# The recurrence of a fused two-block kernel: carrying earlier chunks in running states instead of score blocks

## What was changed

What crosses chunks goes through three running states of 128 x 128 for each head. ScalarE forms `eg` for the last three chunks only and `kb` for the first three, and VectorE's two products shrink to 384 columns; `k0` and `q3` are gone. TensorE transposes the three blocks of decayed keys to tokens (`pe_decayed_keys`, bank ab(2)), ScalarE copies them to SBUF (`act_decayed_keys`), TensorE multiplies each with v of its chunk (`pe_states`, the same bank), and VectorE chains them: the first is copied, each next one is the state before times the chunk's decay plus the new product (`dve_state`). `pe_attend` multiplies states with `qf`, three products of 128 columns. In heads 1 to 7 the transposes stand right behind the vtok transposes, and the state products where `pe_across` was; in head 0 the transposes stand where `pe_across` was, and the state products behind level 3.

```diff
@@ class Head
-        self.cross = m.big[:, 15 * TILE:15 * TILE + 768]
-        self.k0, self.q3 = (m.big[:, 16 * TILE + 256 + n * P:16 * TILE + 256 + (n + 1) * P] for n in range(2))
+        self.kbt = m.big[:, 15 * TILE:15 * TILE + 3 * P]
+        self.states = [m.big[:, 15 * TILE + n * P:15 * TILE + (n + 1) * P] for n in range(3, 6)]
@@ def pe_attend(m, t, i):
-    t.wait_ge(*m.A.at("hgrn", "cross", i))
+    t.wait_ge(*m.V.at("hgrn", "state", i, 2))
...
-    for c, a, b in ((0, 0, 384), (1, 384, 640), (2, 640, 768)):
-        ins = t.op.matmul(bank[:, (c + 1) * P:(c + 1) * P + b - a], x.vtok[:, c * P:(c + 1) * P], x.cross[:, a:b], start=False,
-                          stop=c == 2, skip_group_check=True)
+    for c in range(1, TB):
+        ins = t.op.matmul(bank[:, c * P:(c + 1) * P], x.states[c - 1], x.qf[:, c * P:(c + 1) * P], start=False,
+                          stop=c == TB - 1, skip_group_check=True)
@@ def pe_finish(m, t, i):
-        t.wait_ge(*m.A.at("hgrn", "cross", i))
+        t.wait_ge(*m.A.at("hgrn", "head_rstd", i - 1))
@@ pe_across is gone
+def pe_decayed_keys(m, t, i):
+    t.wait_ge(*m.V.at("hgrn", "decayed", i))
+    if i:
+        t.wait_ge(*m.V.at("hgrn", "state", i - 1, 2))
+    else:
+        t.wait_ge(*m.V.at("hgrn", "f", 1))
+    pe_to_tokens(m, t, ("hgrn", "decayed_keys", i), m.ab(2), Head(m, i).kb, TB - 1)
+
+def pe_states(m, t, i):
+    x = Head(m, i)
+    t.wait_ge(*m.A.at("hgrn", "vtok", i))
+    t.wait_ge(*m.A.at("hgrn", "decayed_keys", i))
+    for c in range(TB - 1):
+        sl = slice(c * P, (c + 1) * P)
+        ins = t.op.matmul(m.ab(2, P, c * P), x.kbt[:, sl], x.vtok[:, sl], start=c == 0, stop=c == TB - 2,
+                          skip_group_check=True)
+    ins.then_inc(*m.T.mark("hgrn", "states", i))
@@ def pe_head(m, t, i):
     pe_to_tokens(m, t, ("hgrn", "vtok", i), m.gb(2), x.vt, TB)
+    if i:
+        pe_decayed_keys(m, t, i)
     if i == 0:
...
-        pe_across(m, t, i)
+        pe_decayed_keys(m, t, i)
         v_tile((0,))
         pe_level(m, t, i, 3)
+        pe_states(m, t, i)
         v_tile((1,))
...
-    pe_across(m, t, i)
+    pe_states(m, t, i)
@@ def act_decayed_keys, called behind the vtok copy (head 0: behind act_log and one high_to)
+    s.wait_ge(*m.T.at("hgrn", "decayed_keys", i))
+    s.op.activation(Head(m, i).kbt, m.ab(2, 3 * P), ACT.Copy).then_inc(*m.A.mark("hgrn", "decayed_keys", i))
@@ def act_head(m, s, i):
-        s.wait_ge(*m.T.at("hgrn", "cross", i - 1))
+        s.wait_ge(*m.V.at("hgrn", "state", i - 1, 2))
-    s.op.activation(x.eg, x.cum, ACT.Exp).then_inc(*m.A.mark("hgrn", "eg", i))
+    s.op.activation(x.eg[:, P:], x.cum[:, P:], ACT.Exp).then_inc(*m.A.mark("hgrn", "eg", i))
-    for c in range(TB):
+    for c in range(TB - 1):
...
-    s.wait_ge(*m.T.at("hgrn", "cross", i))
-    s.op.activation(x.cross, m.ab(1, 768), ACT.Copy).then_inc(*m.A.mark("hgrn", "cross", i))
@@ def dve_across(m, v, i): the products on three chunks; k0 and q3 gone
-    v.op.tensor_tensor(x.kb, x.kb, x.key, ALU.mult).then_inc(*m.V.mark("hgrn", "decayed", i))
-    v.wait_ge(*m.V.at("hgrn", "decayed", i))
-    v.op.tensor_scalar(x.k0, x.kb[:, 0:P], x.eg[:, 2 * P - 1:2 * P], None, ALU.mult)
-    v.op.tensor_scalar(x.q3, x.qf[:, 3 * P:4 * P], x.eg[:, 3 * P - 1:3 * P], None, ALU.mult)\
-        .then_inc(*m.V.mark("hgrn", "across", i))
+    v.op.tensor_tensor(x.kb[:, 0:3 * P], x.kb[:, 0:3 * P], x.key[:, 0:3 * P], ALU.mult)\
+        .then_inc(*m.V.mark("hgrn", "decayed", i))
+
+def dve_state(m, v, i, n):
+    x = Head(m, i)
+    if n == 0:
+        v.wait_ge(*m.T.at("hgrn", "states", i))
+        v.op.tensor_copy(x.states[0], m.ab(2, P)).then_inc(*m.V.mark("hgrn", "state", i, 0))
+        return
+    v.wait_ge(*m.V.at("hgrn", "state", i, n - 1))
+    v.op.scalar_tensor_tensor(out=x.states[n], in0=x.states[n - 1], scalar=x.eg[:, (n + 1) * P - 1:(n + 1) * P],
+                              in1=m.ab(2, P, n * P), op0=ALU.mult, op1=ALU.add).then_inc(*m.V.mark("hgrn", "state", i, n))
@@ def dve_head(m, v, i): heads 1 to 7 (head 0: behind keep_level 3, distances 6 and factors 5)
         dve_cum(m, v, i + 1)
+    dve_state(m, v, i, 0)
     dve_gated(m, v, i - 1)
+    dve_state(m, v, i, 1)
     dve_distances(m, v, i, 6)
+    dve_state(m, v, i, 2)
     dve_level_there(m, v, i, 3)
```

More of the change, by code:

```diff
@@ L1811, in pe_level @@
     pe_pairs(m, t, x, x, ("hgrn", "pairs", i, n), level_bank(n), LEVELS[n])
-def pe_across(m, t, i):
-    x = Head(m, i)
[L1817 to L1827, removed]
+def pe_decayed_keys(m, t, i):
[6 more added lines that the diff above has]
+def pe_states(m, t, i):
+    x = Head(m, i)
+    t.wait_ge(*m.A.at("hgrn", "vtok", i))
[5 more added lines that the diff above has]
+    ins.then_inc(*m.T.mark("hgrn", "states", i))
 def pe_head(m, t, i):
@@ L1989, in act_silu, with act_decayed_keys @@
     s.op.activation(tile, tile, ACT.Silu).then_inc(*m.A.mark("hgrn", what, i))
+def act_decayed_keys(m, s, i):
+    s.wait_ge(*m.T.at("hgrn", "decayed_keys", i))
+    s.op.activation(Head(m, i).kbt, m.ab(2, 3 * P), ACT.Copy).then_inc(*m.A.mark("hgrn", "decayed_keys", i))
 def act_head(m, s, i):
@@ L2013, in act_head @@
     s.op.activation(x.vtok, m.gb(2), ACT.Copy).then_inc(*m.A.mark("hgrn", "vtok", i))
+    if i:
+        act_decayed_keys(m, s, i)
     if not last:
@@ L2022, in act_head @@
         high_to(m, s, u + 4)
+        if i == 0:
+            act_decayed_keys(m, s, i)
         act_silu(m, s, "q", i + 1, Head(m, i + 1).qs)
@@ L2173, in dve_across @@
     v.wait_ge(*m.A.at("hgrn", "eg", i))
-    v.op.tensor_tensor(x.qf, x.qs, x.eg, ALU.mult).then_inc(*m.V.mark("hgrn", "qf", i))
+    v.op.tensor_tensor(x.qf[:, P:], x.qs[:, P:], x.eg[:, P:], ALU.mult).then_inc(*m.V.mark("hgrn", "qf", i))
     v.wait_ge(*m.A.at("hgrn", "to_end", i))
-    v.op.tensor_tensor(x.kb, x.kb, x.key, ALU.mult).then_inc(*m.V.mark("hgrn", "decayed", i))
-    v.wait_ge(*m.V.at("hgrn", "decayed", i))
-    v.op.tensor_scalar(x.k0, x.kb[:, 0:P], x.eg[:, 2 * P - 1:2 * P], None, ALU.mult)
-    v.op.tensor_scalar(x.q3, x.qf[:, 3 * P:4 * P], x.eg[:, 3 * P - 1:3 * P], None, ALU.mult)\
-        .then_inc(*m.V.mark("hgrn", "across", i))
+    v.op.tensor_tensor(x.kb[:, 0:3 * P], x.kb[:, 0:3 * P], x.key[:, 0:3 * P], ALU.mult)\
[9 more added lines that the diff above has]
+                              in1=m.ab(2, P, n * P), op0=ALU.mult, op1=ALU.add).then_inc(*m.V.mark("hgrn", "state", i, n))
 def dve_head_square_low(m, v, i):
```

## The computation

```
forget = lb + (1 - lb) * sigmoid(f);  key = 1 - forget;  log_f = log(forget)
S_t = diag(exp(log_f_t)) S_{t-1} + k_t v_t^T        # state, 128 x 128 for a head
o_t = S_t^T q_t                                     # q = silu(q)
y   = rmsnorm(o) * silu(g)                          # then the output projection
```

## The kernel as it stood

| | us |
|---|---|
| median of 3 runs | 1998.58 (1997.75 to 1999.51) |
| profiled execution: span from first to last instruction | 1996.1 |
| profiled execution: its own total | not listed apart from the span |
| PE busy | 1982.2 (99%) |
| DVE busy | 971.8 (49%) |
| ACT busy | 947.0 (47%) |
| POOL busy | 852.1 (43%) |
| head 3 of the recurrence, attend to attend | 30.17 |

### Profiler output for the unedited kernel

How to read it: one execution, slowest core, us unless ns; L and a number is a source line. 1 busy time by engine, 2 the same in 40 slices (tenths; PEclk the granted TensorE clock), 3 DMA queues, 4 the chain that set the end, 5 groups by cost and what they waited for, 6 DMA issues and landing times.

```text
span 1996.1 us, 26573 instructions
## 1 busy us (share of the span) xinstructions
PE 1982.2 (99%) x10889; PEld 1620.2 (81%) x10889; DVE 971.8 (49%) x1472; ACT 947.0 (47%) x1355; POOL 852.1 (43%) x668
## 2 busy tenths in 40 slices
PE   9999999999999999999999999999999999999999
PEld 7788888878888887788888888888878788888887
DVE  6644443254301324899994553255168746522551
ACT  6665653443223224676674543244268735432441
POOL 2344334535544552443344544444431245444443
PEclk9999999999999999999999999999999999999999
DMA  6122222223232222121222222222211223222221
GB/s 262 53 95 75 74 75 85 96 76 105 98 102 95 95 97 73 64 75 65 71 69 95 97 103 96 89 101 95 90 46 29 80 95 106 95 96 94 99 102 64
DMA packets 51816, 178.30 MB, mean 89 GB/s; under 512 B 5744, under 2 KB 8944, under 8 KB 51568
## 3 DMA queue, kind: packets, MB, share of 16 engines
q1 hardware_dynamic: 51696, 176.61, 26.1%
HBM read 174.49 MB, written 2.10 MB: 88 GB/s over the span
## 4 chain that ended last, share of the span: by engine, by line
PE 95%; DVE 2%; ACT 1%; POOL 0%; DMA 0%; issue 0%; SPq 0%; DVEq 0%; ACTq 0%; POOLq 0%
PE ps_gemm L228 25%; PE ps_gemm L230 24%; PE ps_gemm L229 24%; PE ps_attend L228 4%; PE ps_attend L230 4%; PE ps_attend L229 4%; PE ps_attend L1797 1%; PE ps_attend L923 1%; PE ps_attend L2770 1%; PE ps_attend L1826 1%; PE ps_attend L936 0%; PE ps_gemm L1765 0%; PE ps_attend L2700 0%; PE ps_attend L2748 0%; DVE residual L1319 0%; PE ps_attend L285 0%
## 5 line engine op out<-in xcount | busy, mean ns | idle before, releaser
L3003 POOL TENSOR_TENSOR weights_low<-weights_raw,weights_high 128x512 fp32r<-128x512 f32 (+1 forms) x330 | 420.0, 1273 | 1099.0 <-ACT weights_high L203 1098.8
L228 PE MATMUL ps_gemm<-normed_high,weights_high 128*128 128x512 f32 x1665 | 656.6, 394 | 3.4 <-DVE normed_low L1341 2.7
L230 PE MATMUL ps_gemm<-normed_low,weights_high 128*128 128x512 f32 x1665 | 647.3, 389 | 0.0
L229 PE MATMUL ps_gemm<-normed_high,weights_low 128*128 128x512 f32 x1665 | 647.1, 389 | 0.0
L203 ACT ACTIVATE weights_high<-weights_raw 128x1024 fp32r<-128x1024 f32 (+1 forms) x339 | 338.4, 1006 | 446.4 <-PE ps_attend L230 215.5
L3004 POOL TENSOR_TENSOR weights_low<-weights_raw,weights_high 128x512 fp32r<-128x512 f32 (+1 forms) x330 | 442.1, 1340 | 0.0
L228 PEld LDWEIGHTS ps_gemm<-normed_high,weights_high 128*128 128x128 f32 x1665 | 313.3, 188 | 72.9 <-DVE normed_low L1341 4.2
L230 PEld LDWEIGHTS ps_gemm<-normed_low,weights_high 128*128 128x128 f32 x1665 | 313.4, 188 | 65.1
L229 PEld LDWEIGHTS ps_gemm<-normed_high,weights_low 128*128 128x128 f32 x1665 | 313.5, 188 | 64.0 <-issue 1.9
L228 PE MATMUL ps_gemm<-operands_high_low,weights_high 128*128 128x512 f32 (+1 forms) x552 | 216.0, 391 | 1.3 <-DVE scratch L2603 1.0
L230 PE MATMUL ps_gemm<-operands_high_low,weights_high 128*128 128x512 f32 (+1 forms) x552 | 214.2, 388 | 0.0
(11 more groups left out here) (357 smaller groups left out, 2161.4 us busy)
## 6 DMA issues: line engine op xcount, KB each, us to landing
weights_raw<-weights_full SPq DMA_DIRECT2D x317, 512.0 KB, 3.2
weights_raw<-weights_short SPq DMA_DIRECT2D x24, 128.0 KB, 2.0
residual<-x_tiles SPq DMA_DIRECT2D x4, 512.0 KB, 7.3
out_tiles<-residual SPq DMA_DIRECT2D x8, 256.0 KB, 2.1
parameters<-params SPq DMA_DIRECT2D x1, 1559.5 KB, 9.7
scratch<-memory_tiles SPq DMA_DIRECT2D x2, 256.0 KB, 5.2
scratch<-memory_tiles SPq DMA_DIRECT2D x1, 512.0 KB, 6.1
scratch<-positions SPq DMA_DIRECT2D x1, 256.0 KB, 8.9
```

The lines of the kernel that those rows point to most:

```text
L228: t.op.matmul(out, m.wh[:, c:c + P], xh, start=start and n == 0, stop=False, skip_group_check=True)
L229: t.op.matmul(out, m.wl[:, c:c + P], xh, start=False, stop=False, skip_group_check=True)
L230: ins = t.op.matmul(out, m.wh[:, c:c + P], xl, start=False, stop=stop and n == len(pairs) - 1, skip_group_check=True)
L3003: g.op.tensor_tensor(m.wl[:, a], m.raw[:, a], m.wh[:, a].bitcast(F32), ALU.subtract)
```

## Expected

TensorE, busy 99% of the span, was taken to bound the kernel, with level 4 already starting on VectorE's word. Terms -0.1 + 0.1 + 3.9 + 6.2 + 1.7 = +11.8 on 1998.58 gave 2010.4 us, range 2002.5 to 2017.

## On the chip

Run time went up by 0.64%.

The kernel with running states takes 2011.24 us (median of 4 runs, 2011.0 to 2012.34); the kernel before, run beside it, 1998.16 (4 runs, 1997.63 to 1999.51). The ratio is 1.0064, with a 95% interval of 1.0052 to 1.0076: slower by 13.1 us. The forecast was 2010.4.

A forecast was written before the change was run, and what follows sets the result against it.

The forecast's parts named there:

- The wait in heads 2 to 6: TensorE waits 1.1 for the decayed keys behind the vtok transposes; period 30.95, 0.78 lost a head.
- a wait of 0.62 at level 4: At level 4's pairs, TensorE waits for the chain from f, losing the state products' saving of 0.62.
- TensorE's own saving: In a middle head, products removed less transposes, state and output products added: net -0.95 if nothing waits.
- Head 7: TensorE waits 8.0 for the decayed keys ahead of the g tile; the head's sum +6.2, bounds 0 and 9.
- The clock's 1.7: Behind head 7's long wait the granted clock falls, costing +1.7; 0 if it holds, 3.4 if low twice as long.
- the last attend: Attend behind head 7: shorter by 0.72, counted within head 7's sum of +6.2.
- The state chain on VectorE: Three operations on 128 columns behind level 4's factors take 0.64 (0.3 to 2.0), hidden by 0.67 of room.
- to the first attend: Head 0: 1.25 becomes 0.39 + 0.63, state products wait some 0.15 for ScalarE's copy: -0.1.
- head 1: VectorE comes from head 0 with more room; transposes begin at 9.1 after the attend, cost +0.1.
- Late only in head 7: Rival: middle heads' keys come before GpSimd's second half, so only head 7 waits; +5.8, 2004.4; chance 0.20.
- Clock lost in the middle heads: Rival: each wait of 1.1 in the middle heads costs 1.7 more by lower clock; 2018.9; chance 0.07.
- Faster: Rival: VectorE has head 7's keys ready in time; -3.9, 1994.7; break-even at keys 7 after the attend; chance 0.08.

The follow-up runs named there:

- split later: Kernel after, with ScalarE's weight split moved behind its decays of level 3 in heads 1 to 7: 2003.17 us.
- f first: Kernel after, decayed-key transposes behind the finishing sum of squares, weight split behind level 3's decays, VectorE scaling f ahead of level 1's copy (heads 1 to 6): 1993.89 us.
- states twice: Kernel after, with the three state products of each head made twice: 2012.67 us.
- idle products: Kernel after, with eight unused products of 512 columns on TensorE ahead of head 7's wait: 2010.43 us.
- head 7 behind g: Kernel after, with only head 7's decayed-key transposes moved behind the g tile: 2005.99 us.
- the control: Kernel before, score blocks kept, with only the later weight split (heads 1 to 6) and VectorE taking f ahead of level 1: 2002.59 us.

## Afterwards

### Why the prediction was right

*The wait in heads 2 to 6: right, somewhat small.* Forecast 1.1, a wait of 0.62 at level 4, a period of 30.95; measured 0.97, 0.50 and 31.14. The keys came 9.86 after the attend rather than 9.77, and three transposes push level 1 by 0.48 rather than 0.39, which makes the 0.19: I counted each at the pitch at which the next begins, and left out the change into and out of the short products. The order was the other one that I had named: VectorE's low part got in ahead of GpSimd. The reason given was shown too: with GpSimd out of the way (split later) the wait disappears.

*TensorE's own saving: -0.95 a head was too large.* With no wait but a hair's breadth at the attend it is 0.79 (f first). The difference is mostly in the attend: 907.66 - 905.94 for both halves, 1.72, is 0.56 under before, and I had 0.72. It changed little in the sum: where TensorE waits for the keys, an attend that is 0.16 longer only shortens that wait (0.97 instead of 1.1), and the state products' saving ends at level 4, as "states twice" showed.

*Head 7.* Forecast a wait of 8.0, measured 7.69: the keys came 11.03 after the attend, against 11.0, but TensorE arrived at 3.34 (1041.54 - 7.69 - 1030.51) and not at 3.07, in part because the attend shrank by less. The clock's 1.7 is 1.7: the g tile took 1049.23 - 1042.09 = 7.14 where it had taken 5.66, and the transposes ahead of it 0.55 to the next start, which "idle products" did in 0.30. Head 7 as a whole grew by 9.14; forecast 6.2 + 0.72 (the last attend is counted apart) + 1.7 = 8.6. Of the 0.5 between them 0.3 is a new wait for VectorE's factors ahead of the last level (1061.12), for which I had no term.

*The state chain on VectorE: hidden, as said.* The copy and the two chained operations last 0.29, 0.34 and 0.34:

```profile
928.60 0.29 DVE L2201 COPY scratch<-ps_attend 128x128 f32<-128x128 f32 x1
...
929.41 0.34 DVE L2204 SCALAR_TENSOR_TENSOR scratch<-scratch,ps_attend 128x128 f32<-128x128 f32 x1
...
930.34 0.34 DVE L2204 SCALAR_TENSOR_TENSOR scratch<-scratch,ps_attend 128x128 f32<-128x128 f32 x1
```

From one start to the next they hold VectorE for 0.21, 0.26 and 0.26, 0.73 against my 0.64.

*The sum by stretches,* from the attends of the two traces: to the first attend +1.15 (forecast -0.1), head 1 -0.05 (+0.1), heads 2 to 6 +4.85 (+3.9), head 7 +9.14 (+8.6), the last attend -0.63 (-0.72); together 14.5 of the spans' 14.4. The term that is furthest off is head 0. Nothing waits there that did not wait before, but the granted clock fell in this execution; the last row is the kernel before:

```profile
822.00:824.00 2.00, 1.20 (x22) 0.96 (x20) 1.90 (x6) 1.35 (x4) 0.00 (x0) 0.86 0.00 0
824.00:826.00 2.00, 2.00 (x10) 1.57 (x6) 2.00 (x6) 1.27 (x3) 0.00 (x0) 0.50 0.00 0
...
822.00:824.00 2.00, 1.20 (x22) 0.95 (x22) 1.90 (x6) 1.39 (x4) 0.00 (x0) 1.00 0.00 0
```

The same stretch before had TensorE busy for the same 1.20 at a clock of 1.00. What the fall is worth can be read from "head 7 behind g", whose first seven heads are those of the kernel after and whose clock held: from the first pairs of level 0 to the first attend it takes 23.52 (842.51 - 818.99), the kernel before 23.86 and this execution 24.96. So the change took 0.34 off head 0, and the fall put 1.44 on.

Head 1 came out by luck. With the clock held its transposes waited 0.83 for the keys and it lasted 30.92, 0.76 over before, where I had +0.1. In this execution TensorE came out of head 0 so late that the keys were there. With the clock held the two heads together make +0.4 and the sum of the stretches would be 13.8, by this estimate; the medians differ by 13.1. Whether the other three executions had the fall isn't shown; their spans of 2009.2 to 2009.4, 1.1 to 1.3 under the profiled one, would fit that they had not. The forecast median is nearer to the measured one (0.8) than its sum is (11.8 against 13.1), since it started from 1998.58 and not from 1998.16.

*The rivals.* Late only in head 7: out, five middle heads waited. Clock lost in the middle heads: out; from 846 to 1030 it was granted in full, here around the wait in head 3.

```profile
914.00:916.00 2.00, 1.03 (x8) 0.69 (x7) 1.75 (x2) 0.60 (x1) 0.86 (x1) 1.00 0.07 20
```

Faster: that the chain breaks even where the keys come 7 after the attend wasn't tried as such, but the f-first kernel shows what it takes: a place where the keys are in time, and a shorter chain to level 4.

### What to carry to other kernels

A change that removes TensorE work can still lose, if a product moves ahead of work that does not need it: read from the profile before when its input is ready, and place the consumer behind the filler that covers this time (here the g tile in head 7 was worth 5 to 7 us of 13). Ahead of counting saved products, look for the place where another engine is already only just in time; here level 4 swallowed the saving until the chain to it was shortened. Where VectorE and GpSimd both read from SBUF, a shift of half a microsecond can decide whether VectorE is held up (GpSimd at 28.25 instead of 28.82 in the control), so a reordering must be tried in the kernel that it is meant for.

### What the runs showed of the hardware

A VectorE product with two SBUF inputs that meets a GpSimd subtraction ends about half a microsecond after it, near its own length: in the kernel after, 384 columns end 915.28 against 913.13 + 1.73 = 914.86 (0.42), 512 columns 913.72 against 913.17 (0.55). The Trainium skill (SBUF — State Buffer, "SBUF: two separate sides") says that VectorE, in an operation with two SBUF inputs, and GpSimd, in one that reads SBUF, share a pair of ports, and that the one that starts first holds the pair for its whole instruction while the other blocks; these rows agree, and show that two streams then take turns, GpSimd's 1.29 becoming 1.7 to 1.85.

The granted clock fell to 0.50 in head 0, behind waits of 1.21 and 0.80 and with TensorE busy for 1.20 of 2 us, in four of the twelve traces; in the other eight it held at 1.00 there, with the same waits. Head 0 takes 24.87 to 25.04 in the four, and 23.48 to 23.52 in five others with the same work. The fall of the earlier trace rows, from which the prediction took its price, stands in the trace of the kernel before alone; in the other eleven the clock held in that stretch. In head 7 it fell behind each long wait (7.69 in the kernel after, 7.67 in "states twice", 5.34 in "split later"), held behind 2.30 ("head 7 behind g"), and held behind the waits of about 1 in the middle heads. What tells the executions apart in which it fell behind short waits stays open.
